# Two passes instead of three in the value product of attention, with the two halves of the result added outside TensorE

**Profile.** One profiled execution on the slowest core, in us unless ns is written; L12 is line 12 of the kernel. 1 busy time (PEld: TensorE's weight loads), 2 busy tenths in 40 slices (PEclk: granted clock), 3 DMA queues, 4 the chain that ended last, 5 costly groups with the idle time before them and its releaser, 6 DMA issues.

```text
span 610.1 us, 8647 instructions; the slowest of 8 cores (607.0 to 610.1 us)
## 1 busy us (share of the span) xinstructions
PE 526.8 (86%) x3151; PEld 474.4 (78%) x3151; DVE 438.1 (72%) x729; ACT 331.5 (54%) x498; POOL 182.8 (30%) x319
## 2 busy tenths in 40 slices
PE   1278999796999669999978989969999999999980
PEld 1268977695878569988768878768999999999970
DVE  3688799979687586631368855568888887887836
ACT  3468999997587606610356652037555555555420
POOL 1366768758260340450023341002110000000002
PEclk9568999898999979999979999979999999999997
DMA  8913060000003324340002045065655555554201
GB/s 248 307 39 104 1 208 0 2 1 2 0 1 91 109 69 136 107 139 0 9 35 74 32 111 200 0 213 176 207 204 176 180 200 176 184 193 174 104 0 69
DMA packets 18368, 65.29 MB, mean 107 GB/s; under 512 B 2179, under 2 KB 2579, under 8 KB 18326
## 3 DMA queue, kind: packets, MB, share of 16 engines
q1 hardware_dynamic: 18326, 64.75, 32.4%
HBM read 63.69 MB, written 1.05 MB: 106 GB/s over the span
## 4 chain that ended last, share of the span: by engine, by line
PE 58%; DVE 14%; ACT 11%; issue 6%; POOL 5%; DMA 3%; SPq 1%; POOLq 0%; DVEq 0%; ACTq 0%
PE pair L190 14%; PE pair L191 14%; PE pair L192 13%; PE pair L1512 9%; PE pair L1465 5%; DVE xc L983 2%; DMA z<-in_x 2%; DVE neg_max L1176 2%; POOL hT_lo L561 2%; ACT z L774 1%; ACT probs L855 1%; PE pair L1408 1%; POOL state L597 1%; ACT hT_hi L725 1%; DVE h_part L970 1%
## 5 line engine op out<-in xcount | busy, mean ns | idle before, releaser
L190 PE MATMUL pair<-h1T_hi,ffn_hi 128*128 128x258 f32 x352 | 100.8, 286 | 0.5 <-DVE h1T_lo L1223 0.5
L191 PE MATMUL pair<-h1T_lo,ffn_hi 128*128 128x258 f32 x352 | 100.2, 285 | 0.0
L192 PE MATMUL pair<-h1T_hi,ffn_lo 128*128 128x258 f32 x352 | 100.1, 284 | 0.0
L933 DVE TENSOR_TENSOR ffn_lo<-raw,ffn_hi 128x1024 fp32r<-128x1024 f32 x66 | 80.3, 1219 | 7.0 <-ACT ffn_hi L717 6.9
L717 ACT ACTIVATE ffn_hi<-raw 128x1024 fp32r<-128x1024 f32 x66 | 69.3, 1053 | 7.4 <-DMA raw<-in_weights 7.1
L700 POOL TENSOR_SCALAR up<-up,cols 128x2 f32<-128x2 f32 x44 | 17.1, 389 | 174.6 <-ACT up L909 174.5
L190 PEld LDWEIGHTS pair<-h1T_hi,ffn_hi 128*128 128x128 f32 x352 | 67.4, 191 | 1.5 <-DVE h1T_lo L1223 0.6
L191 PEld LDWEIGHTS pair<-h1T_lo,ffn_hi 128*128 128x128 f32 x352 | 67.7, 192 | 0.9
L192 PEld LDWEIGHTS pair<-h1T_hi,ffn_lo 128*128 128x128 f32 x352 | 67.2, 191 | 0.0
L190 PE MATMUL pair<-hT_hi,wxl_hi 128*128 128x384 f32 (+2 forms) x160 | 58.3, 364 | 3.6 <-DVE wxl_lo L933 1.8
L192 PE MATMUL pair<-hT_hi,wxl_lo 128*128 128x384 f32 (+2 forms) x160 | 57.6, 360 | 0.0
(11 more groups left out here) (197 smaller groups left out, 1403.9 us busy)
## 6 DMA issues: line engine op xcount, KB each, us to landing
raw<-in_weights SPq DMA_DIRECT2D x95, 512.0 KB, 3.5
z<-in_x SPq DMA_DIRECT2D x16, 512.0 KB, 7.8
gain<-in_ln_g SPq DMA_DIRECT2D x2, 512.0 KB, 8.0
shift<-in_ln_b SPq DMA_DIRECT2D x2, 512.0 KB, 8.5
out<-z SPq DMA_DIRECT2D x2, 512.0 KB, 2.7
gain<-in_ln_in_g SPq DMA_DIRECT2D x1, 512.0 KB, 10.8
shift<-in_ln_in_b SPq DMA_DIRECT2D x1, 512.0 KB, 12.2
b_out<-in_b_out SPq DMA_DIRECT2D x1, 512.0 KB, 5.2
```

The lines of the kernel that those rows point to most:

```text
L190: pe.matmul(out, w_hi, x_hi, start=start, stop=False)
L191: pe.matmul(out, w_hi, x_lo, start=False, stop=False)
L192: return pe.matmul(out, w_lo, x_hi, start=False, stop=stop)
L933: step = v.tensor_tensor(out=lo, in0=src, in1=f32(hi), op=ALU.subtract)
```

**Old kernel.**

- time, median of 3 runs: 611.86 us (611.48 to 622.64)
- the profiled execution: 611.93 us, span 610.1 us on its slowest core
- PE (TensorE matmul) busy: 526.8 us, 86% of the span
- DVE (VectorE) busy: 438.1 us, 72%
- ACT (ScalarE) busy: 331.5 us, 54%
- POOL (GpSimd) busy: 182.8 us, 30%
- attention, first maximum to start of output product: 301.70 to 360.94 us

**Reference program.**

```python
def chunk_band_attention(q, k, v, rel_table):     # 8 heads of 64, chunks of 64, 8 chunks back
    ...
    scores = jnp.einsum('bcqhd,bckhd->bhcqk', q, kb).astype(jnp.float32) * (HEAD_DIM ** -0.5)
    ...
    scores = scores + bias[None, :, None]
    scores = jnp.where(valid[None, None, :, None, :], scores, NEG_INF)
    p = jax.nn.softmax(scores, axis=-1).astype(v.dtype)
    o = jnp.einsum('bhcqk,bckhd->bcqhd', p, vb)
    return o.reshape(bsz, s, D_ATTN)

def hybrid_mixer(...):
    z = x @ w_in + b_in
    q, k, v, xl, gl = jnp.split(z, ...)
    y_attn = chunk_band_attention(q, k, v, rel_table)
    ...
    y = jnp.concatenate([y_attn, y_lru], axis=-1)
    return y @ w_out + b_out
```

**Modification.**

`v_hi` and `v_lo` become two views of one tile, in which the 64 high columns of a head stand beside its 64 low columns. With that as the weights of one matmul, PSUM's rows 0 to 63 hold the high values' product and rows 64 to 127 the low values' product. There are two passes, with the high and the low probabilities; low*low is thereby included. ScalarE copies rows 64 to 127 with the bias to `y_tmp`, VectorE adds rows 0 to 63 to it (`y_sum`), and one step later ScalarE rounds `y_sum` to `y_hi` and VectorE writes the remainder `y_lo`. TensorE waits for `out_sum` in place of `out_lo` before it writes a PSUM bank again. The loop over steps is one longer.

```diff
--- before.py
+++ after.py
@@ -62,7 +62,7 @@
 COLS = {}
 _at = 0
 for _name, _n in (("g0", KD), ("b0", KD), ("b_in", 20), ("taps", CW * NA), ("conv_b", NA), ("b_a", NA),
-                  ("b_x", NA), ("lam", NA), ("keep", CORES), ("far", HEADS), ("far_halo", 1)):
+                  ("b_x", NA), ("lam", NA), ("keep", CORES), ("far", HEADS), ("far_halo", 1), ("b_v", HEADS)):
     COLS[_name] = _at
     _at += _n
 NCOLS = _at
@@ -109,7 +109,7 @@
 ATT = [("halo", 0)] + [(h, i) for h in range(HEADS) for i in range(2)]
 NU = len(ATT)
 TURN_LAG = 2
-ATT_STEPS = 2 * HEADS + 7
+ATT_STEPS = 2 * HEADS + 8
 
 
 def window(u):
@@ -232,8 +232,8 @@
     q_rest = m.at(R_Z + ZP * 4 + HEADS * Q * 4, "q_rest", [HEADS, Q], F32R)
     gl = m.at(R_Z + ZP * 4 + 2 * HEADS * Q * 4, "gl", [NA, Q])
     b_out = m.at(R_LRU + 32768, "b_out", [D])
-    v_hi = m.at(R_RING, "v_hi", [KT, DA], F32R)
-    v_lo = m.at(R_RING + KT * DA * 4, "v_lo", [KT, DA], F32R)
+    v_both = m.at(R_RING, "v_both", [KT, HEADS, 2, HD], F32R)
+    v_hi, v_lo = v_both[:, :, :, 0, :], v_both[:, :, :, 1, :]
 
     HB, QZ = 32, 3 * P
     qz_hi = m.at(R_GW, "qz_hi", [QZ], F32R)
@@ -287,6 +287,8 @@
     var_eps = m.little("var_eps", [3, 1])
     rstd = m.little("rstd", [3, 1])
     minus_half = m.little("minus_half", [1])
+    y_tmp = m.at(R_GW + 3072 - 1056, "y_tmp", [Q])
+    y_sum = m.at(R_HT + 41088 + 14464, "y_sum", [Q])
     neg_max, total, inv_total = (m.little(n, [3, 1]) for n in ("neg_max", "total", "inv_total"))
     assert m.base + m.small <= nc.sbuf_usable_end, (m.base + m.small, nc.sbuf_usable_end)
 
@@ -347,9 +349,9 @@
         "pool_const", "soft_act", "rates_ready", "proj_done", "proj_hi", "proj_lo", "mask_done", "q_halo_done", "res_row",
         "carried", "y_lru_done", "valid_done", "near_ready", "xc_in", "recip_done", "down_tile"))
     (scored, max_done, exp_done, normed, probs_turned, split_hi, split_lo, halo_copied, attended, out_hi,
-     out_lo, y_lru_hi, y_lru_lo) = map(sem, (
+     out_lo, out_rest, out_sum, y_lru_hi, y_lru_lo) = map(sem, (
         "scored", "max_done", "exp_done", "normed", "probs_turned", "split_hi", "split_lo", "halo_copied",
-        "attended", "out_hi", "out_lo", "y_lru_hi", "y_lru_lo"))
+        "attended", "out_hi", "out_lo", "out_rest", "out_sum", "y_lru_hi", "y_lru_lo"))
     (mixed, half_mixed, summed, var1, rstd1, h1_ready, h1_turned, h1_hi, h1_lo, up_done, up_in, up_ready, conv1_done,
      gelu_done, product_done, hid_hi_done, hid_lo_done, down_done, carried2, var2, rstd2, y_ready) = map(sem, (
         "mixed", "half_mixed", "summed", "var1", "rstd1", "h1_ready", "h1_turned", "h1_hi", "h1_lo", "up_done",
@@ -823,7 +825,7 @@
                     step = nc.scalar.activation(gl[:, c, :], src, ACT.Gelu_apprx_tanh,
                                                 bias=col("b_in", 4 * NA + c))
                 if kind == "v":
-                    step = nc.scalar.activation(v_hi[:, c, :], src, ACT.Copy)
+                    step = nc.scalar.activation(v_hi[:, c, :, :], src.rearrange("p (h n) -> p h n", h=HEADS), ACT.Copy)
                 step.then_inc(proj_hi, 1)
 
             for stage, i in PROJECT:
@@ -875,11 +877,15 @@
                 if u < NU:
                     exponent(u)
                 if (h := out_at(u)) is not None:
-                    rows_h = slice(HD * (h % 2), HD * (h % 2) + HD)
                     act.wait_ge(attended, h + 1)
-                    nc.scalar.activation(y_hi[rows_h, h // 2, :], bank(6 + h % 2)[rows_h, 0:Q], ACT.Identity,
-                                         bias=cols[rows_h, COLS["b_in"] + 2 * NA + h // 2:
-                                                   COLS["b_in"] + 2 * NA + h // 2 + 1]).then_inc(out_hi, 1)
+                    if h:
+                        act.wait_ge(out_sum, h)
+                    nc.scalar.activation(y_tmp[0:HD, :], bank(6 + h % 2)[HD:P, 0:Q], ACT.Identity,
+                                         bias=cols_of(rows_of(1), "b_v", h)).then_inc(out_rest, 1)
+                if (h := out_at(u - 1)) is not None:
+                    rows_h = rows_of(h % 2)
+                    act.wait_ge(out_sum, h + 1)
+                    nc.scalar.activation(y_hi[rows_h, h // 2, :], y_sum[rows_h, :], ACT.Copy).then_inc(out_hi, 1)
                 for j in OUT_JOBS_AT.get(u, ()):
                     weights_hi(j)
             for f in range(3):
@@ -1118,7 +1124,8 @@
                                                       f32(q_both[at, h, :]), ALU.add, ALU.subtract)
                     step.then_inc(proj_lo, 1)
                 if kind == "v":
-                    v.tensor_tensor(out=v_lo[:, c, :], in0=src, in1=f32(v_hi[:, c, :]), op=ALU.subtract
+                    v.tensor_tensor(out=v_lo[:, c, :, :], in0=src.rearrange("p (h n) -> p h n", h=HEADS),
+                                    in1=f32(v_hi[:, c, :, :]), op=ALU.subtract
                                     ).then_inc(proj_lo, 1)
 
             for stage, i in PROJECT:
@@ -1201,13 +1208,17 @@
                 if 0 <= u - TURN_LAG < NU:
                     split_low(u - TURN_LAG)
                 if (h := out_at(u)) is not None:
-                    rows_h = slice(HD * (h % 2), HD * (h % 2) + HD)
+                    rows_h = rows_of(h % 2)
+                    dve.wait_ge(out_rest, h + 1)
+                    if h:
+                        dve.wait_ge(out_hi, h)
+                    v.tensor_tensor(out=y_sum[rows_h, :], in0=bank(6 + h % 2)[0:HD, 0:Q], in1=y_tmp[0:HD, :],
+                                    op=ALU.add).then_inc(out_sum, 1)
+                if (h := out_at(u - 1)) is not None:
+                    rows_h = rows_of(h % 2)
                     dve.wait_ge(out_hi, h + 1)
-                    v.scalar_tensor_tensor(y_lo[rows_h, h // 2, :], bank(6 + h % 2)[rows_h, 0:Q],
-                                           cols[rows_h, COLS["b_in"] + 2 * NA + h // 2:
-                                                COLS["b_in"] + 2 * NA + h // 2 + 1],
-                                           f32(y_hi[rows_h, h // 2, :]), ALU.add, ALU.subtract
-                                           ).then_inc(out_lo, 1)
+                    v.tensor_tensor(out=y_lo[rows_h, h // 2, :], in0=y_sum[rows_h, :],
+                                    in1=f32(y_hi[rows_h, h // 2, :]), op=ALU.subtract).then_inc(out_lo, 1)
                 for j in OUT_JOBS_AT.get(u, ()):
                     weights_lo(j)
             for f in range(3):
@@ -1424,13 +1435,14 @@
                 pe.wait_ge(split_lo, 2 * h + 3)
                 pe.wait_ge(halo_copied, 2 * h + 2)
                 if h >= 2:
-                    pe.wait_ge(out_lo, h - 1)
+                    pe.wait_ge(out_sum, h - 1)
                 seen = [(2, 0, Q), (3, 0, Q), (4, 0, Q), (1, 0, HALO + P), (0, 0, HALO), (5, HALO, Q),
                         (6, HALO + P, Q)]
                 for n, (j, lo, hi) in list(enumerate(seen))[3 * part:3 + 4 * part]:
-                    vs = (v_hi[:, j, bass.ts(h // 2, P)], v_lo[:, j, bass.ts(h // 2, P)])
-                    last = three_passes(nc.tensor, bank(6 + h % 2)[:, lo:hi], *vs, pT_hi[h % 2][:, j, lo:hi],
-                                        pT_lo[h % 2][:, j, lo:hi], n == 0, n == KT - 1)
+                    vs = v_both[:, j, h, :, :].rearrange("p t n -> p (t n)")
+                    out_h = bank(6 + h % 2)[:, lo:hi]
+                    nc.tensor.matmul(out_h, vs, pT_hi[h % 2][:, j, lo:hi], start=n == 0, stop=False)
+                    last = nc.tensor.matmul(out_h, vs, pT_lo[h % 2][:, j, lo:hi], start=False, stop=n == KT - 1)
                 if part:
                     last.then_inc(attended, 1)
 
@@ -1580,6 +1592,7 @@
         parts += [by_tile(flat["lru_conv_w"][k]) for k in range(CW)]
         parts += [by_tile(flat[n]) for n in ("lru_conv_b", "lru_b_a", "lru_b_x", "lru_lambda")]
         parts += [keep, np.broadcast_to(far, (P, HEADS)), far_halo]
+        parts += [np.tile(flat["b_in"][2 * DA:3 * DA].reshape(HEADS, HD).T, (2, 1))]
         own["cols"] = f(np.concatenate(parts, axis=1))
         own["valid"] = f(np.where(np.arange(FIRST_KEY, T) < start, NEG, 0.0)[None, :])
         cores.append(own)
```

**Estimate beforehand.** Attention steps were taken to be ended mainly by VectorE and ScalarE alternating, little by TensorE. 3.5 us more, minus 1.2 and 0.7 saved, gives 1.6 us more: 613.5 us, range 609.5 to 618.

**After the run.** The kernel now needs 0.94% more time.

The kernel became slower: the ratio to the kernel before is 1.0094, 95% interval 1.0075 to 1.0114, which is 5.8 us on 611.85 us, so about 617.6 us. The prediction was 1.6 us more, 613.5 us. The profiled execution took 618.87 us, with a span of 617.0 us on its slowest core. Three of the six executions after (median of all 622.49 us), and those of the first four experiments, beside which the kernel before itself took 641 us, had a lower clock over long stretches on several cores, so the ratio leaves them out, and those experiments are read by stages, on cores that such a stretch had not reached by then.

What follows compares the result with a forecast made beforehand.

Steps and rivals of the forecast that it cites:

- The second pair costs about 0.7 us in each of five even steps, 3.5 us: Attention, while units are scored: ScalarE rounds after the exponential, VectorE subtracts before its next inverse; 3.5 us more.
- the last head's longer path: End of attention: the last head's longer path is hidden, since its row of the output product comes last; no cost.
- Against it stand 1.2 us of TensorE's stretch in the chain: Attention, 337.19 to 342.19 us, where TensorE takes over the chain of waits: fewer matmuls save about 1.2 us.
- And 0.7 us in the last head's product: Last head's value product, between the last probsT_lo and the start of L1465 at 360.94: about 0.7 us saved.
- A less busy TensorE could be throttled more and lose 3 to 5 us: TensorE's clock, granted at 0.77 where it was 77% busy: a danger of losing 3 to 5 us, outside the sum.
- both gains: The savings of 1.2 us in TensorE's stretch in the chain and 0.7 us in the last head's value product.

Runs made afterwards that it cites:

- the first four experiments: Kernel after with, in turn: third pass in all heads; third pass in last four heads; old operation pair; ScalarE rounding before the exponential. Read by stages, not timed.

**Why the prediction was right on the direction and short on the size.**

- **The main cause.** The change lost 5.8 us (ratio 1.0094) by two costs. Half is a second pair of dependent operations in every other step of attention, in which VectorE waits for ScalarE: four steps of 2.32 us became 2.94 to 3.20 us, 3.0 us in sum. The other is that TensorE, with a third of its value product gone, was granted 1.2 instead of 2.4 GHz at the end of attention, from between 353 and 356 us to between 364 and 370 us, on all eight cores. With the third pass put back (a repeat of the low one) and nothing else touched, the clock stayed at 1.00 and the kernel was 3.6 us slower than before instead of 5.8: the missing pass costs 2.2 us net. That figure is uncertain by about 1.7 us; that it is a cost and no gain is shown by the stages too, 103.8 us from first maximum to up product (the matmuls after the output product) with the third pass and 105.4 to 106.9 without.
- **"The second pair costs about 0.7 us in each of five even steps, 3.5 us."** The second pair is ScalarE's rounding of the sum (y_hi) and VectorE's remainder (y_lo), one step behind the sum. The mechanism was right. There are four such steps, not five, since the fifth would end in a maximum that doesn't exist; they cost 0.75 us on average. That it is the wait and not the work was shown by moving ScalarE's rounding ahead of the exponential: the same operations, and the steps fell from 52.7 to 50.2 us, 2.5 of the 3.0. That the last head's longer path stays hidden behind the output product was right as well: with the third pass put back, the two stages behind the steps took 9.3 and 41.6 us, against 9.4 and 41.6 before.
- **"Against it stand 1.2 us of TensorE's stretch in the chain."** This term failed. TensorE did stand in the chain from 337 to 342 us, but the two steps there lasted 3.05 and 2.32 us, as long as the last two, which VectorE and ScalarE ended; most likely the engines arrive together and the chain names one. With two passes and the old pair of operations, the steps took 49.6 us against 49.7, so the term was 0.1.
- **"And 0.7 us in the last head's product."** This was the term that failed by sign. The stretch from the last maximum to the output product grew from 9.4 to 10.8 us, because its transposes (1.31 us for five instead of 0.75) and its value matmuls (0.21 us apart instead of 0.12) ran at half clock. On cores of the kernel with two passes and the old operations that kept the clock there, the stretch took 8.6 us, 0.8 less, as forecast; the clock turned the sign. The output stage behind it grew by another 0.4 us on five cores and 1.9 us on three.
- **"A less busy TensorE could be throttled more and lose 3 to 5 us."** Named as a danger beside the sum and left out of the likeliest time, it was what happened, at 2.2 us net by the time, and 1.8 to 3.2 us by the stages (10.8 + 42.0 against 9.4 + 41.6, and 10.7 + 43.5). The profile before had the warning, and a plainer one than the average that was read from it (0.77 where TensorE was 77% busy, at 310 to 320 us). In shorter stretches the clock of that core was already 0.50 from 308 to 311 and from 315 to 317 us, in the same stage, before any value product. The 77% also hides how little TensorE did, since it counts matmuls stretched by the low clock: 41 matmuls in 10 us, against 64 to 78 in each of the next four stretches. Whether the clock would fall could be weighed only roughly, but a share of such a loss belonged in the sum.
- **What put the sum wrong.** Predicted were 3.5 - 1.2 - 0.7 = 1.6 us. Measured by the stages are about 3.1 - 0.1 for the steps and 1.8 (five cores) or 3.2 us (three cores) for what stands behind them, so 4.7 or 6.1 us in sum. The 5.8 us of the time, which is that of the slowest core, lie between. The direction was no luck, since the pair of operations alone outweighs both gains as forecast; that 617.6 us still falls into the range (609.5 to 618) rests on its upper end, where the clock was weighed as a danger.
- **What stays open.** What decides on a core whether the clock falls. In a kernel with early rounding and the third pass for the last four heads, four cores kept the clock (three of them with spans of 608.7 to 610.0 us, the fourth 611.9 with longer steps) and four lost it (612.7 to 613.8), in one execution of one program. With two passes and the old operations four cores lost it and four, which came to this point 12 us later, kept it; with all three passes one core of sixteen, in two executions, dipped to 0.68 in a stretch of 5 us, for 0.5 us more, and two came there at 0.81. Less work on TensorE makes the fall likelier, from none of eight cores before to eight of eight after; no run here shows more.

**What to carry to other kernels.**

Before taking work from TensorE, see whether it ends steps, by the lengths of the steps and not by its name in the chain: where steps last the same whoever ends them, its saving may be worth next to nothing, here 0.1 us. Where it already has gaps and its granted clock dips, less work on it can cost time: here 56 matmuls fewer made it slower, also with no operation added. An operation added between two engines that hand a step back and forth should go where its engine waits anyway; the dependent pair placed after the handover, 0.84 us of work, added 0.62 to 0.88 us to each step.

**What the runs showed of the hardware that was not expected.**

- Taking matmuls away slowed the stage: two passes with the old operations took 101.9 us from first maximum to up product against 100.8, with the clock at 0.50 to 0.60 from 355 to 360 us.
- The clock is each core's own affair: in one execution four cores fell to 0.50 or 0.54 in a stretch of 5 us and four stayed at 1.00, and one of each kind had been alike in the 5 us before (TensorE 4.00 us busy with 36 matmuls).
- Reading SBUF instead of PSUM made VectorE no faster here: y_lo from two SBUF tiles 424 ns, y_sum from PSUM and SBUF 420 ns, both 64x258. In "VectorE: DVE Perf Modes" (The TRN2 errata), the Trainium skill gives (N+151)/0.96 ns for a float32 tensor_tensor addition; as an estimate that is 426 ns at N = 258, and the 424 ns of y_lo, a subtraction of the same kind, agree.
- One y_lo on each core took three times as long, 1.29 to 1.30 us, while GpSimd was in its own operation of 2.37 us. It ended 0.28 us after GpSimd did, here on core 5:

```profile
363.55 2.37 POOL L556 TENSOR_TENSOR wo_lo<-raw,wo_hi 128x1024 fp32r<-128x1024 f32 x1 [4.66 <-ACT wo_hi L719]
364.00 0.42 DVE L1215 TENSOR_TENSOR y_sum<-pair,y_tmp 64x258 f32<-64x258 f32 x1 [0.74 <-ACT y_tmp L883]
364.90 1.30 DVE L1220 TENSOR_TENSOR y_lo<-y_sum,y_hi 64x258 fp32r<-64x258 f32 x1 [0.48 <-ACT y_hi L888]
```

  y_sum, with one input in PSUM, ran beside it at its usual 0.42 us. "Advanced Engine Details and Errata" (DVE Details) of the Trainium skill says that GpSimd shares one of VectorE's two ports; this trace is in line with that, and no run tested it. It cost nothing here: with the third pass put back, the same y_lo took 1.31 us and the output stage 41.6 us, as before.
